# Order, weight slots and PSUM banks in the head of a conformer and gMLP step

### What is the reference?

```python
def _conv_mixer(h, ctx, w_pw1, b_pw1, ...):                      # h = _rmsnorm(x, conv_norm_g)
    a = h @ w_pw1 + b_pw1                                        # (B, L, 2D), D = 1024
    glu = a[..., :D_MODEL] * jax.nn.sigmoid(a[..., D_MODEL:])
    ...
for i in range(DEPTH):
    xp = xp + op                     # op: the mixer of layer i on _rmsnorm(xp)
    xp = xp + _swiglu(_rmsnorm(xp, ffn_norm_g[i]), ...)
```

### Which lines change?

Pw1 weights get six slots, with a map from block to slot. The bank ring takes all eight banks until the first convolution statistic, which takes banks 0 and 1 out of it. On every tile the first channel block issues the two halves' matmuls piece by piece (pw1_group); on tile 1 all three blocks do so together, with tile 2's statistic after five pieces. The sample's three blocks share one bank for each half. GpSimd squares tiles 2 and 3. Tile 1 arrives and is squared in four pieces. VectorE's normalisation of tiles 2 and 3 is cut in three with a gating after each part.

```diff
+W_SLOT = [0, 1, 2, 3, 4, 5, 0, 1]
-    if site == "cn" and t == 0:
+    if site == "cn":
         return [0, 2, 4, 6], 2
+    RA += [at(f"RA{4 + i}", [128, 2, 8, 128], BF16, O_CH0 + 4096 * i) for i in range(2)]
-    banks = Banks(2, 6)
+    banks = Banks(0, 8)
...
+        def pw1_group(cs, t, stat_of=None):
+            places = []
+            for c in cs:
+                if t == 0:
+                    pe.wait_ge(*n.at(f"ra{W_SLOT[c]}s", c))
+                for i, key in enumerate(("p1a", "p1g")):
+                    b, before = banks.take((key, UNIT[(c, t)]))
+                    places.append((b, before, c, i, key))
+            for k in range(8):
+                pe.wait_ge(*n.at("ht", "cn", t, k))
+                if k == 5 and stat_of is not None:
+                    norm_stat("cn", stat_of)
+                x = ht(t, k).rearrange("p (n q i) -> p q n i", n=4, q=NPH)
+                for b, before, c, i, key in places:
+                    if k == 0 and before:
+                        pe.wait_ge(*n.at("free", *before))
+                    ins = pe.matmul(PS[b][:, :], RA[W_SLOT[c]][:, i, k, :], x, start=(k == 0), stop=(k == 7))
+                    if k == 7:
+                        ins.then_inc(*n.tick(key, UNIT[(c, t)]))
+        def pw1_sample():
+            for i, key in enumerate(("p1a", "p1g")):
+                b, before = banks.take((key, UNIT[(0, 4)]))
+                pe.wait_ge(*n.at("free", *before))
+                pe.wait_ge(*n.at("ht", "cn", 4, 7))
+                for c in range(3):
+                    for k in range(8):
+                        ins = pe.matmul(PS[b][:, 64 * c:64 * c + 64], RA[W_SLOT[c]][:, i, k, :], ht(4, k), start=(k == 0), stop=(k == 7))
...
         def conv_stat(c):
             if c == 0:
                 pe.wait_ge(*n.at("consts"))
+                for before in banks.leave([0, 1]):
+                    pe.wait_ge(*n.at("free", *before))
...
# TensorE's order
-        pw1(0, 0)
+        pw1_group([0], 0)
         pw1(1, 0)
         pw1(2, 0)
-        for c in range(3):
-            pw1(c, 4)
         norm_stat("cn", 1)
-        pw1(0, 1)
-        pw1(1, 1)
-        norm_stat("cn", 2)
-        pw1(2, 1)
-        pw1(0, 2)
+        pw1_sample()
+        pw1_group([0, 1, 2], 1, stat_of=2)
+        pw1_group([0], 2)
+        pw1(1, 2)
         norm_stat("cn", 3)
-        pw1(1, 2)
         pw1(2, 2)
-        for c in range(3):
-            pw1(c, 3)
+        pw1_group([0], 3)
+        pw1(1, 3)
+        pw1(2, 3)
...
# ScalarE's order
-        square("cn", 1, 0, 4)
+        square("cn", 1, 0, 2)
+        square("cn", 1, 2, 4)
         sigmoid(2, 0)
-        square("cn", 1, 4, 8)
+        square("cn", 1, 4, 6)
+        square("cn", 1, 6, 8)
+        preload(AF.Ln)
+        root("cn", 1)
+        preload(AF.Sigmoid)
         for c in range(3):
             sigmoid(c, 4)
         preload(AF.Ln)
-        root("cn", 1)
+        root("cn", 2)
         preload(AF.Sigmoid)
-        sigmoid(0, 1)
-        squares("cn", 2)
-        sigmoid(1, 1)
+        for c in range(3):
+            sigmoid(c, 1)
         preload(AF.Ln)
-        root("cn", 2)
-        sigmoid(2, 1)
-        squares("cn", 3)
-        sigmoid(0, 2)
         root("cn", 3)
-        sigmoid(1, 2)
-        sigmoid(2, 2)
+        preload(AF.Sigmoid)
+        for c in range(3):
+            sigmoid(c, 2)
...
# VectorE's order
         for c in range(3):
             gated(c, 0)
+        norm("cn", 1)
         for c in range(3):
             gated(c, 4)
-        norm("cn", 1)
-        gated(0, 1)
-        gated(1, 1)
-        norm("cn", 2)
-        gated(2, 1)
-        gated(0, 2)
-        norm("cn", 3)
-        gated(1, 2)
-        gated(2, 2)
+        for t in (2, 3):
+            norm("cn", t, range(0, 3))
+            gated(0, t - 1)
+            norm("cn", t, range(3, 6))
+            gated(1, t - 1)
+            norm("cn", t, range(6, 8))
+            gated(2, t - 1)
...
# GpSimd
+        def square(t, c):
+            pool.wait_ge(*n.at(f"x{t}_{c // 4}", 0))
+            pool.tensor_tensor(out=ht(t, c, c + 2), in0=xtile(t, c, c + 2), in1=xtile(t, c, c + 2),
+                               op=ALU.mult).then_inc(*n.tick("sqp", t, c))
...
         load_c(1)
         load_c(2)
-        pool.wait_ge(*n.at("x2_0", 0))
-        load_c(3)
-        pool.wait_ge(*n.at("x3_1", 0))
+        for c in (0, 2, 4, 6):
+            square(2, c)
+        for c in (0, 2, 4, 6):
+            square(3, c)
+            if c == 4:
+                load_c(3)
         for c in range(3):
             w_load(c)
             hr_load(c)
         load_c(4)
         load_c(5)
         load_c(6)
+        load_c(7)
+        load_p(2)
         w_load(3)
-        load_c(7)
         hr_load(3)
+        load_p(3)
...
# SyncE
-        x_load(1, 2)
+        x_load(1, 4)
```

More of the change, by code:

```diff
@@ L123, in take, with leave @@
         return b, before
+    def leave(self, gone):
+        turn = self.turn % len(self.ring)
+        self.ring, self.turn = [b for b in self.ring[turn:] + self.ring[:turn] if b not in gone], 0
+        return [self.owner[b] for b in gone]
     def join(self, new):
@@ L337, in whole, with p1, p1_freed @@
         return 3 if t > 4 else t
+    def p1(key, c, t):
+        o = 64 * c if t == 4 and c < 3 else 0
+        return PS[banks.of[(key, UNIT[(c, t)])]][:, o:o + TILES[t][1]]
+    def p1_freed(key, c, t, event):
+        if t != 4 or c > 2:
+            n.mark(("free", key, UNIT[(c, t)]), event)
+        elif c == 2:
+            n.mark(("free", key, UNIT[(0, 4)]), event)
     def vcol(c0, c=0):
@@ L409, in norm_stat @@
             ins.then_inc(*n.tick("ms", site, t))
+        def pw1_group(cs, t, stat_of=None):
[25 more added lines that the diff above has]
+                        ins = pe.matmul(PS[b][:, 64 * c:64 * c + 64], RA[W_SLOT[c]][:, i, k, :], ht(4, k), start=(k == 0), stop=(k == 7))
+                ins.then_inc(*n.tick(key, UNIT[(2, 4)]))
+                for c in range(2):
+                    n.mark((key, UNIT[(c, 4)]), (key, UNIT[(2, 4)]))
+                for c in (1, 2):
+                    banks.of[(key, UNIT[(c, 4)])] = b
         def pw1(c, t):
@@ L414, in pw1 @@
                 if i == 0 and t == 0:
-                    pe.wait_ge(*n.at(f"ra{c % 4}s", c))
+                    pe.wait_ge(*n.at(f"ra{W_SLOT[c]}s", c))
                 b, before = banks.take((key, u))
@@ L419, in pw1 @@
                 for k in range(8):
-                    if i == 0 and c == 0:
-                        pe.wait_ge(*n.at("ht", "cn", t, k))
                     x = ht(t, k) if t == 4 else ht(t, k).rearrange("p (n q i) -> p q n i", n=4, q=NPH)
-                    ins = pe.matmul(PS[b][:, :w], RA[c % 4][:, i, k, :], x, start=(k == 0), stop=(k == 7))
+                    ins = pe.matmul(PS[b][:, :w], RA[W_SLOT[c]][:, i, k, :], x, start=(k == 0), stop=(k == 7))
                 ins.then_inc(*n.tick(key, u))
@@ L779, in square @@
                 else:
-                    act.wait_ge(*n.at(f"x{t}_{c0 // (2 if t == 0 else 4)}", 0))
+                    act.wait_ge(*n.at(f"x{t}_{c0 // 2}", 0))
             else:
@@ L802, in sigmoid @@
                 act.wait_ge(*n.at("gat", u - 2))
-            act.activation(out=SIG[u % 2][:, :w], in_=PS[banks.of[("p1g", u)]][:, :w], func=AF.Sigmoid,
+            act.activation(out=SIG[u % 2][:, :w], in_=p1("p1g", c, t), func=AF.Sigmoid,
                            bias=vcol(V_B1G, c), scale=1.0).then_inc(*n.tick("sig", u))
-            n.mark(("free", "p1g", u), ("sig", u))
+            p1_freed("p1g", c, t, ("sig", u))
         def conv(c):
@@ L1063, in gated @@
             u, g = UNIT[(c, t)], GST[c % 3]
-            a1 = PS[banks.of[("p1a", u)]]
+            a1 = p1("p1a", c, t)
             if t == 0 and c >= 3:
@@ L1084, in gated @@
             ins.then_inc(*n.tick("gat", u))
-            n.mark(("free", "p1a", u), ("gat", u))
+            p1_freed("p1a", c, t, ("gat", u))
         def taps(lo, hi):
@@ L1464, in w_load @@
             pool.dma_start(out=WVB[n0 % NWV][:], in_=wv_d[:, n0, :]).then_inc(*n.tickd(f"wv{n0 % NWV}", n0))
+        def square(t, c):
+            pool.wait_ge(*n.at(f"x{t}_{c // 4}", 0))
+            pool.tensor_tensor(out=ht(t, c, c + 2), in0=xtile(t, c, c + 2), in1=xtile(t, c, c + 2),
+                               op=ALU.mult).then_inc(*n.tick("sqp", t, c))
+            n.mark(("sqa", "cn", t, c), ("sqp", t, c))
         def load_c(c):
[L1467 to L1470, removed]
+            if c >= 6:
+                pool.wait_ge(*n.at("p1g", last_unit(c - 6)))
+            pool.dma_start(out=RA[W_SLOT[c]][:].rearrange("p a k n -> p (a k n)"), in_=w_pw1[:, c, :]) \
+                .then_inc(*n.tickd(f"ra{W_SLOT[c]}s", c))
         def load_p(m2):
-            pool.wait_ge(*n.at("p1g", UNIT[(4 + m2, 4)]))
+            pool.wait_ge(*n.at("p1g", last_unit([6, 7, 2, 3][m2])))
             pool.dma_start(out=RP[m2][:], in_=w_pw2[:, m2, :].rearrange("p (k n) -> p k n", k=8)) \
```

(17 more changed lines are left out.)

### What does the profiler show before the change?

One profiled execution on the slowest core, in us unless ns is written; L12 is line 12 of the kernel. 1 busy time (PEld: TensorE's weight loads), 2 busy tenths in 40 slices (PEclk: granted clock), 3 DMA queues, 4 the chain that ended last, 5 costly groups with the idle time before them and its releaser, 6 DMA issues.

```text
span 1531.0 us, 23842 instructions; the slowest of 8 cores (1518.3 to 1531.0 us)
## 1 busy us (share of the span) xinstructions
PE 1462.4 (96%) x8676; PEld 734.4 (48%) x8676; DVE 715.4 (47%) x1206; ACT 451.9 (30%) x664; POOL 48.5 (3%) x100
## 2 busy tenths in 40 slices
PE   5889988899999899999999999999999999999996
PEld 2355666444444444444544555444444444444554
DVE  3443336665634636125348644553533512525357
ACT  4534454444011010110245465523111011010254
POOL 0000000000000000000000000000000000000000
PEclk9899996899999999999999999999999999999999
DMA  9377679302222103031206588561212104011014
GB/s 240 61 144 192 148 193 214 90 1 56 56 73 56 29 1 70 0 58 25 57 0 123 94 142 150 97 126 22 56 28 42 28 1 83 16 41 28 1 63 165
DMA packets 57758, 117.56 MB, mean 77 GB/s; under 512 B 4415, under 2 KB 41791, under 8 KB 49934
## 3 DMA queue, kind: packets, MB, share of 16 engines
q0 software_dynamic: 12672, 67.77, 25.2%
q1 hardware_dynamic: 44974, 48.26, 10.3%
HBM read 161.05 MB, written 24.44 MB: 121 GB/s over the span
## 4 chain that ended last, share of the span: by engine, by line
PE 86%; DMA 4%; DVE 4%; issue 2%; ACT 2%; SPq 1%; DVEq 0%; ACTq 0%
PE ps L396 67%; PE ps L423 6%; PE ps L615 4%; PE ps L503 3%; PE ps L408 2%; DMA gsc<-GST 2%; PE ps L453 1%; PE ps L468 1%; DVE HT L1053 1%; DVE YF L1453 1%; SPq L1579 1%; DVE XT L1166 1%; DMA XT<-xt 1%; DMA GA<-gsc 1%; PE ps L641 1%
## 5 line engine op out<-in xcount | busy, mean ns | idle before, releaser
L396 PE MATMUL ps<-HT,RB 128*128 128x512 bf16 (+1 forms) x3392 | 733.8, 376 | 2.2 <-DVE XT L1209 1.3
L396 PEld LDWEIGHTS ps<-HT,RB 128*128 128x128 bf16 x3392 | 329.5, 98 | 381.6 <-issue 8.5
L396 PE MATMUL ps<-HID,RB 128*128 128x512 bf16 (+2 forms) x1792 | 318.8, 339 | 4.0 <-DVE XT L1166 2.7
L1166 DVE TENSOR_TENSOR XT<-ps,XT 128x512 f32<-128x512 f32 (+2 forms) x408 | 228.6, 586 | 76.4 <-PE ps L396 75.8
L396 PEld LDWEIGHTS ps<-HID,RB 128*128 128x128 bf16 x1792 | 152.5, 98 | 168.7 <-issue 5.2
L1159 DVE TENSOR_TENSOR HID<-ps,SGB 128x512 bf16<-128x512 f32 (+2 forms) x114 | 64.7, 581 | 239.7 <-PE ps L396 211.2
L1159 DVE TENSOR_TENSOR HID<-ps,SG 128x512 bf16<-128x512 f32 (+1 forms) x110 | 64.0, 595 | 219.8 <-PE ps L396 184.1
L859 ACT ACTIVATE SG<-ps 128x512 f32<-128x512 f32 (+1 forms) x110 | 57.3, 522 | 348.9 <-PE ps L396 335.8
L859 ACT ACTIVATE SGB<-ps 128x512 f32<-128x512 f32 (+2 forms) x114 | 57.7, 510 | 343.9 <-PE ps L396 342.2
L423 PE MATMUL ps<-HT,RA 128*128 128x512 bf16 x512 | 122.7, 395 | 8.5 <-DVE HT L1053 7.5
L784 ACT ACTIVATE HT<-XT 128x1024 bf16<-128x1024 f32 (+2 forms) x62 | 79.6, 1300 | 124.6 <-PE ps L396 46.6
(11 more groups left out here) (143 smaller groups left out, 881.8 us busy)
## 6 DMA issues: line engine op xcount, KB each, us to landing
RB<-w_in POOLq DMA_DIRECT2D x16, 1024.0 KB, 12.7
RB<-w_gate POOLq DMA_DIRECT2D x10, 1024.0 KB, 11.6
RB<-w_up POOLq DMA_DIRECT2D x10, 1024.0 KB, 11.9
RB<-w_down POOLq DMA_DIRECT2D x10, 1024.0 KB, 9.0
csc<-STG SPq DMA_DIRECT2D x16, 544.0 KB, 7.6
RB<-w_out POOLq DMA_DIRECT2D x8, 1024.0 KB, 15.2
XT<-xt SPq DMA_DIRECT2D x6, 1024.0 KB, 13.6
y_p<-YF SPq DMA_DIRECT2D x6, 1024.0 KB, 3.9
```

The costliest lines, as they stand in the source:

```text
L396: ins = pe.matmul(PS[b][:, :cols], w, x, start=(i == 0), stop=(i == len(pairs) - 1))
L1166: dve.tensor_tensor(out=xtile(t, m), in0=PS[banks.of[("dm", l, s, t, m)]][:, :w], in1=xtile(t, m), op=ALU.add).then_inc(*n.tick("xd", l, s ...
```

### What were the times without the change?

| | us |
|---|---|
| median of 3 runs | 1535.17 |
| the profiled execution's own time | 1532.19 |
| span of its slowest core | 1531.0 |
| spans of the 8 cores | 1518.3 to 1531.0 |
| TensorE busy | 1462.4 (96% of the span) |
| VectorE busy | 715.4 (47%) |
| ScalarE busy | 451.9 (30%) |
| GpSimd busy | 48.5 (3%) |
| TensorE busy in 0 to 100 us | 78.5 |

### What happened to the run time?

The kernel now needs 0.71% more time.

The changed kernel has a median of 1552.44 us over 20 runs (1531.24 to 1717.89) against 1532.79 us for the kernel before (20 runs, 1527.70 to 1749.05). The ratio is 1.0071, 95% interval [1.0039, 1.0103]. The ratios here leave out runs in which a die fell well behind at a lower clock, five of the 20 of the changed kernel. Of the 15 that are left, seven took 1551 to 1554 us, with two to four cores of a die at a granted clock of 0.95 to 0.97 over their span; the other eight took 1531.2 to 1535.8 us, on average 1533.3, which is 1.0011 of the 1531.6 us that the kernel before took on average. Two more timings of the same kernel gave 1.0026 [1.0002, 1.0050] and 1.0002 [0.9990, 1.0015]; the first of these holds one run of 1551.69 us at the lower clock, and without it the ratio is 1.0019. So the forecast gain of 6 us is not there.

What follows compares the result with a forecast made beforehand. TensorE was taken to bound the head, losing about 19 us there to waits and half-pace matmuls. Gains of some 8 us less 2 for stalls gave 6 us: 1529 us, 8 in 10 between 1523 and 1535.

Steps and rivals of the forecast that it cites:

- tile 0's first channel block done sooner: Head, tile 0: the first channel takes both halves of each piece as VectorE makes it, gaining about 1.5 us.
- an earlier start of tile 1's normalisation: Head, tile 1: its statistic no longer waits behind the sample's gating; normalisation starts near 37.4 instead of 39.94, 2.5 us earlier.
- a group of matmuls on tile 1 that runs unbroken: Head, tile 1: six matmuls per piece (1.3 us) outlast VectorE's 0.67, with tile 2's statistic inside; gains 3 to 4 us.
- two stalls later: Head, tiles 2 and 3: gatings between thirds of a normalisation wait for sigmoids, stalling TensorE 1 to 2 us each; 2 subtracted.
- a wait that was expected to stay: The 4.87 us wait for the second channel's shuffle stays, as three weight loads still go out beside it.
- GpSimd's squares were to end near 52 us: Head: GpSimd starts squares at 33.5 us, when tile 2 lands; at 2 to 2.5 us each they end in time.
- the case against the forecast: Head: GpSimd's squares take 4 us each and slow VectorE's reads; tile 3's statistic waits until 66 us, stalls grow: 1541 us.

### Why was the prediction wrong?

The prediction put 6 us of gain into the head: tile 0's first channel block done sooner, an earlier start of tile 1's normalisation, a group of matmuls on tile 1 that runs unbroken, less two stalls later. The changed kernel gained nothing. Where no core was at a lower clock it took 1533.3 us, 1.0011 of the time before; two more timings gave 1.0026 and 1.0002. That 1533 us lies inside the stated 1523 to 1535 us is luck: a loss in the head was covered in part by the end of a wait that was expected to stay.

**The main cause of the missing gain is that GpSimd's squares of tiles 2 and 3 hold up VectorE's normalisation of tile 1.** Eight pieces took 17.02 us instead of 5.39, TensorE waited piece by piece and then 7.17 us more, and came back at half pace, at a granted clock of 0.50. With these squares back on ScalarE and the rest of the change kept, the kernel took 1523.67 us, 0.9942 of the time before; with tile 2's squares on ScalarE and tile 3's on GpSimd behind the normalisation, 1523.52 us, 0.9932. With the squares on GpSimd as the only change to the kernel before, it took 1536.20 us, 1.0032. With GpSimd idle and VectorE made nearly as slow by repeated work, it took 1533.93 us, 1.0016, so nothing but the slow pieces is needed.

Point by point:

- Six matmuls per piece were to outlast VectorE's 0.67 us, so that tile 1 runs unbroken. This step failed. It took VectorE's pace from a profile in which GpSimd computed nothing, and the sum put nothing for what the squares do to it. The measured pace was 2.13 us a piece (17.02 / 8), which six matmuls of 1.46 us do not outlast. With the squares on ScalarE the step holds: tile 1 and the statistic inside it ran through in 12.3 us.
- GpSimd's squares were to end near 52 us at 2 to 2.5 us each, in time. They ended at 53.4 us, at 2.33 us each beside VectorE and 1.89 alone. The time of the squares was right, but it was the wrong question: that they slow VectorE stood only in the case against the forecast, with squares of 4 us each and 1541 us. The mechanism of that case came true, its sizes did not.
- Taking both halves of tile 0's first channel block together was to gain 1.5 us. Tile 0's matmuls took 13.2 us instead of 15.25, so 2.1 us.
- Tile 1's normalisation was to start near 37.4 us. It started at 36.92.
- Two later stalls were to be 1 to 2 us each, and the sum took 2 for both. They were 1.5 and 1.7 us in the changed kernel, and 2.3 to 3.0 and 1.7 on the eight cores with all squares on ScalarE, so this term was too small. Even so, TensorE with all squares on ScalarE reached the sample's matmuls of channel block 3, behind all tiles, at 92.3 us on the mean of the cores, against 100.0 before: 7.7 us ahead, somewhat more than the 6 us forecast.
- The 4.87 us wait for the second channel block's data was to stay. It did not, on any of the eight cores; before the change it was 0 to 4.9 us. This is what hid the loss: over the cores that kept their clock the changed kernel was 3.7 us behind at block 3 and 0.4 at the second projection, and the core with the longest wait before went from 5.3 us behind to 1.2 ahead. In the kernel with all squares on ScalarE the lead grows in the same stretch from 7.7 to 9.8 us, which fits its gain of about 9 us by the ratio (1531.6 x 0.0058). Why the wait went was not tested; with the squares alone on GpSimd and the weight loads in their old order, it was not there either.

The Trainium skill, page "GPSIMD Engine Reference", section "Specifications", says that GpSimd shares its SBUF interfaces with VectorE and that VectorE instructions with two SBUF inputs contend. The traces agree: normalisations read the input and the root from SBUF and went from 0.75 to 2.38 us, while gatings of the sample, which read one input from PSUM, kept their 0.28 to 0.32 us beside the squares. That rule, applied to the diff, names the collision before it is run.

What stays open is the lower clock. It made the first timing of the changed kernel 1.0071 and not 1.0011, and its median 1552.44 us: in the profiled execution cores 6 and 7, at 0.81 from about 64 to 224 us, came to the second projection at 267.7 and 271.7 us, the other six at 245.3 to 249.4. Two or more cores with 0.95 to 0.97 over the span came in 13 of 44 runs of the changed kernel, but 10 of these are of the first timing of 20. They came in one of the 46 runs of the kernel before whose clocks are on record, in two of 12 with the slowed VectorE, and in none of 25 of the other three kernels. That they go with TensorE's long wait in the head (5.5 to 7.2 us on the cores of the changed kernel) is a guess and was not shown: the kernel with the squares alone on GpSimd had waits of 3.7 to 9.6 us there and none of its 12 runs is among them.

### What carries over to other kernels?

Before work moves to GpSimd, look at what VectorE does in the same stretch: here an instruction with two inputs in SBUF took turns with GpSimd's, and its time became GpSimd's (2.38 us beside 2.33). Put such work where VectorE is idle or, like the short gatings here, reads an input from PSUM; where another engine is idle, as ScalarE was here from 38.8 to 54.5 us, leave it there. Where a group of matmuls is fed piece by piece, check that the feeding engine keeps the pace under the new load, not the pace of the old profile.

### What did the runs show of the hardware?

Two engines that each do their work in 0.75 us (VectorE, 512 columns) and 1.89 us (GpSimd, 1024 columns) took 2.38 and 2.33 us side by side: GpSimd lost a fifth, VectorE two thirds of its pace.

Cores 6 and 7 of the changed kernel's profiled execution had a granted clock of 0.81, between the two levels of 1.2 and 2.4 GHz, from about 64 to 224 us, and 1.00 again after that where it was busy, while cores 4 and 5 of the same die had 1.00 from 64 to 220 us. What set it off is not known. The windows of core 7 (length, busy time and count of TensorE, its weight loads, VectorE, ScalarE and GpSimd, then the granted clock, DMA share and GB/s):

```profile
70.00:80.00 10.00, 9.81 (x38) 3.97 (x37) 3.46 (x6) 4.49 (x7) 0.00 (x0) 0.81 0.00 0
...
140.00:160.00 20.00, 19.97 (x154) 12.17 (x153) 6.68 (x11) 8.35 (x14) 1.06 (x2) 0.81 0.47 124
...
200.00:220.00 20.00, 20.00 (x119) 9.79 (x117) 4.57 (x6) 5.41 (x9) 0.53 (x1) 0.81 0.55 138
```
